# First mixer: four places of roundings and rests reordered, two norm weights spread by TensorE

### What is the reference?

```python
for l in range(2):
    h = rmsnorm(x, norm_mix[l])
    # l == 0: forgetting attention and differential attention share one input and one output projection
    # l == 1: sliding-window attention with sinks
    x = x + (mixer_fox_diff if l == 0 else mixer_swa)(h, ...)
    h = rmsnorm(x, norm_ffn[l])              # the two norm weights of the change
    x = x + peer_ffn(h, ...)                 # product keys pick 8 x 16 experts of 16384 for each token:
                                             # sum over picks of softmax * gelu(u[e] . h) * v[e]
return rmsnorm(x, norm_final)
```

### What does the change do?

Order of work: in the blocks 4 (KF) and 5 (VF), the rounding on ScalarE and the rest on VectorE of a quarter become separate items, "hi" and "lo", which may stand at different places of the list; quarter 1 of block 3 moves up. Norm weights: both rows come as one row of 8 KB on one partition, TensorE multiplies it with a row of ones into four banks, and ScalarE copies these to `gain`. `gain` no longer shares its place with `mix`, and the scratch for descriptors of the indirect DMA is halved to make room. Of the 24 transposes at TensorE's start 6 stay.

```diff
@@ -65,7 +65,7 @@
 RING = 3
 SBUF_ALIGN = 32
 
-SCRATCH = 8192
+SCRATCH = 4096
 
 SPLIT = [at for at in BLOCK if at[0] == "in" and at[1] == 0]
 SPLITS = {at: m for m, at in enumerate(SPLIT)}
@@ -145,13 +145,21 @@
     return [("split", m, q) for q in quarters or range(QUARTERS)]
 
 
+def roundings(m, *quarters):
+    return [("hi", m, q) for q in quarters]
+
+
+def rests(m, *quarters):
+    return [("lo", m, q) for q in quarters]
+
+
 FIRST = [("squares",), ("root",)] + split(1, 0, 1) + [("in", KD, 0), ("in", KD, 1), ("f",), ("both", VD, 0), ("rope", KD, 0)] + split(1, 2)
 FIRST += [("rope", KD, 1), ("fT",), ("lam",), ("abs",)] + split(1, 3) + [("logs",), ("both", VD, 1)] + split(2, 0) + [("in", VD, 0)]
-FIRST += split(2, 1, 2, 3) + [("log",), ("in", VD, 1), ("T", KD, 0), ("T", KD, 1)] + split(3, 0) + [("in", QD, 0), ("rope", QD, 0)] + split(3, 1)
+FIRST += split(2, 1, 2, 3) + [("log",), ("in", VD, 1), ("T", KD, 0), ("T", KD, 1)] + split(3, 0, 1) + [("in", QD, 0), ("rope", QD, 0)]
 FIRST += [("begin", QF, 0)] + split(3, 2, 3) + [("exp table",), ("T", QD, 0), ("masks",)] + split(4, 0) + [("in", QF, 0)] + split(4, 1)
-FIRST += [("step", 0), ("cum",)] + split(4, 2) + [("begin", KF, 0), ("step", 1)] + split(4, 3) + [("in", KF, 0), ("T", QF, 0), ("step", 2)]
-FIRST += split(5, 0) + [("bias",), ("begin", KF, 1), ("T", KF, 0), ("step", 3)] + split(5, 1) + [("in", KF, 1), ("T", KF, 1), ("begin", VF, 0)]
-FIRST += split(5, 2) + [("step", 4)] + split(5, 3) + [("in", VF, 0), ("step", 5)]
+FIRST += roundings(4, 2, 3) + [("step", 0)] + rests(4, 2, 3) + [("cum",), ("begin", KF, 0), ("step", 1), ("in", KF, 0), ("T", QF, 0)]
+FIRST += roundings(5, 0) + [("step", 2)] + rests(5, 0) + [("begin", KF, 1), ("T", KF, 0)] + roundings(5, 1, 2) + [("bias",), ("step", 3)]
+FIRST += rests(5, 1, 2) + [("in", KF, 1), ("begin", VF, 0), ("T", KF, 1)] + roundings(5, 3) + [("step", 4)] + rests(5, 3) + [("in", VF, 0), ("step", 5)]
 FIRST += [("begin", VF, 1), ("step", 6), ("in", VF, 1), ("step", 7), ("step", 8), ("begin out", 0), ("step", 9), ("mixT", 0)]
 FIRST += [("begin out", 1), ("step", 10), ("outs", 0, 0, 4), ("mixT", 1), ("outs", 1, 0, 2), ("outs", 0, 4, C), ("outs", 1, 2, C)]
 
@@ -296,7 +304,7 @@
         h_rows = sb("h_rows", [P, D])
         h_t = sb("h_t", [P, TT, C, P])
         x_first = h_t.rearrange("p a c t -> p (a c t)").rearrange("p (h a c t) -> p h a c t", h=2, a=TT, c=C // 2)
-        gain = sb("gain", [P, 2, D])
+        gain, mix = sb("gain", [P, DEPTH, D]), sb("mix", [P, D])
         keys = sb("keys", [P, DEPTH, LISTS, KEYS])
         ring = sb("ring", [P, RING, C * COLS])
         slots = sb("slots", [P, SLOTS * 2 * D])
@@ -366,7 +374,7 @@
         bias_f, sub_gain = masks_in[:, CM["f_bias"]], masks_in[:, CM["subln"]]
         lam_in = masks_in[:, CM["lam"]].rearrange("p (a e) -> p a e", a=4)
         pr = part(2, T)
-        mix = gain[:, 0, :]
+        gain_rows, ones = k_t.rearrange("p k t -> p (k t)")[0:1], gate_l[0:1, 0, :]
 
         part = pool_of(slots, SLOTS * 2 * D)
         k_two, v_own = part(KV_HEADS, 2, HD), part(KV_HEADS, HD)
@@ -414,7 +422,7 @@
         logit_masks_in = sem("logit_masks_in")
         scan_in = sem("scan_in")
         gates_in = sem("gates_in")
-        gain_in = [sem(f"gain_in{k}") for k in range(2)]
+        gain_in, ones_ready, gain_spread, gain_ready = (sem(name) for name in ("gain_in", "ones_ready", "gain_spread", "gain_ready"))
         gain_part_in = sem("gain_part_in")
         x_part_ready = sem("x_part_ready")
         keys_in = sem("keys_in")
@@ -492,6 +500,10 @@
 
             return ps_lg[:, :, k % 2 * T:(k % 2 + 1) * T]
 
+        def spread_bank(n):
+
+            return (ps_lg, ps_tr)[n // 2][:, n % 2, :]
+
         def slot(i):
             s = i % SLOTS * 2 * D
             return slots[:, s:s + D], slots[:, s + D:s + 2 * D]
@@ -515,10 +527,7 @@
         @block.sync
         def _(sp):
             sp.dma_start(cf[:], consts).then_inc(consts_in, 16)
-
-            def load_gain(k):
-                place = (k + 1) % 2
-                sp.dma_start(gain[:, place, :], gains[k].partition_broadcast(P)).then_inc(gain_in[place], 16)
+            sp.dma_start(gain_rows, gains[0:DEPTH].rearrange("k d -> (k d)").unsqueeze(0)).then_inc(gain_in, 16)
 
             def load_turned(half):
                 sp.dma_start(x_first[:, half].rearrange("p a c t -> p (a c t)"), x_t[half]).then_inc(x_t_in[half], 16)
@@ -551,12 +560,7 @@
             sp.dma_start(masks_in[:, 0:CM_KEPT], masks[:, 0:CM_KEPT]).then_inc(logit_masks_in, 16)
             load_block(4)
             load_block(5)
-            load_gain(0)
             for n in LOAD_ORDER[6:LATE_BLOCK]:
-                if n == BLOCK["in", 1, 0]:
-
-                    sp.wait_ge(mix_turned, 1)
-                    load_gain(1)
                 load_block(n)
                 if n == BLOCK["out", 0, 0]:
                     sp.dma_start(keys[:, 1], keys_t[1]).then_inc(keys_late, 16)
@@ -579,6 +583,7 @@
 
         @block.gpsimd
         def _(pool):
+            pool.memset(ones, 1.0).then_inc(ones_ready, 1)
             pool.memset(q_pad, 0.0).then_inc(zeroed, 1)
             pool.wait_ge(consts_in, 16)
             pool.tensor_copy(fold[:].rearrange("p (n t) -> p n t", n=COPIES),
@@ -792,11 +797,17 @@
                         src = (xo, x_rest)[tt]
                         squares(src[:, half * COLS:(half + 1) * COLS], tt and 2 * DEPTH + 1, half)
 
+            for n in range(2 * DEPTH):
+                act.wait_ge(gain_spread, n + 1)
+                copy(gain[:, n // 2, n % 2 * COLS:(n % 2 + 1) * COLS], spread_bank(n)).then_inc(gain_ready, 1)
+                if n == 1:
+                    rows_hi(*H_SPLIT[0])
             for q, at in enumerate(H_SPLIT):
-                rows_hi(*at)
+                if q:
+                    rows_hi(*at)
                 split_hi(0, q)
             for item in FIRST:
-                if item[0] == "split":
+                if item[0] in ("split", "hi"):
                     split_hi(*item[1:])
                 elif item[0] == "in":
                     take_rows(*item[1:])
@@ -1144,14 +1155,14 @@
                     to = xo[:, half * COLS:(half + 1) * COLS]
                     dve.tensor_tensor(to, to, ps_lg[:, half, :], ALU.add).then_inc(x_new, 1)
 
-            def before_peer(l, place, loads):
+            def before_peer(l):
 
                 k = 2 * l + 1
                 for half in range(2):
                     turned_out(k, 0, half)
                 row_root(k)
-                dve.wait_ge(gain_in[place], 16 * loads)
-                normed(h_rows[:], xo[:], k, place).then_inc(h_done, 1)
+                dve.wait_ge(gain_ready, 2 * DEPTH)
+                normed(h_rows[:], xo[:], k, l).then_inc(h_done, 1)
                 dve.wait_ge(h_done, l + 1)
 
             dve.wait_ge(consts_in, 16)
@@ -1166,7 +1177,7 @@
                     rows_lo(0, tt, half)
                     split_lo(0, 2 * half + tt)
             for item in FIRST:
-                if item[0] == "split":
+                if item[0] in ("split", "lo"):
                     split_lo(*item[1:])
                 elif item == ("root",):
                     row_root(0)
@@ -1188,7 +1199,7 @@
                     gate_operands()
                 elif item[0] == "step":
                     attention_step(item[1])
-            before_peer(0, 1, 1)
+            before_peer(0)
             peer(0)
 
             for half in range(2):
@@ -1213,7 +1224,7 @@
             link(dve.tensor_tensor(den1, den1, sink_e, ALU.add))
             link(dve.reciprocal(rden1, den1))
             dve.tensor_tensor(p1, ex1, rden1.unsqueeze(2).to_broadcast([P, KV_HEADS, P]), ALU.mult).then_inc(probs_ready, 1)
-            before_peer(1, 0, 1)
+            before_peer(1)
             peer(1)
 
             dve.wait_ge(gain_part_in, 16 * COPIES)
@@ -1518,8 +1529,12 @@
                     ins.then_inc(pick_used, 1)
 
             pe.wait_ge(consts_in, 16)
-            skipped = ("split", "squares", "root", "rope", "abs", "lam", "logs", "log", "masks", "bias", "exp table")
-            for _ in range(24):
+            skipped = ("split", "hi", "lo", "squares", "root", "rope", "abs", "lam", "logs", "log", "masks", "bias", "exp table")
+            pe.wait_ge(ones_ready, 1)
+            pe.wait_ge(gain_in, 16)
+            for n in range(2 * DEPTH):
+                pe.matmul(spread_bank(n), ones, gain_rows[:, n * COLS:(n + 1) * COLS], start=True, stop=True).then_inc(gain_spread, 1)
+            for _ in range(6):
                 pe.transpose(ps_pv[:, 0:P], ident, ident)
             for item in FIRST:
                 if item[0] in skipped:
```

### What does the profiler show before the change?

How to read it: one execution, slowest core, us unless ns; L and a number is a source line. 1 busy time by engine, 2 the same in 40 slices (tenths; PEclk the granted TensorE clock), 3 DMA queues, 4 the chain that set the end, 5 groups by cost and what they waited for, 6 DMA issues and landing times.

```text
span 708.6 us, 6146 instructions; the slowest of 8 cores (696.2 to 708.6 us)
## 1 busy us (share of the span) xinstructions
PE 475.4 (67%) x1873; PEld 241.5 (34%) x1873; DVE 370.0 (52%) x959; ACT 250.4 (35%) x703; POOL 174.3 (25%) x171
## 2 busy tenths in 40 slices
PE   6997799989747657567487386396666886432332
PEld 5775565885212222122132131141222543200000
DVE  4674530773374474564653743834433428738443
ACT  4685341143242332342242243332232342524222
POOL 1000000303414324323233243152330003253430
PEclk9998999999989989979979979889999998555555
DMA  9997779798999999999999999999999996999993
GB/s 252 318 327 213 200 248 301 255 322 265 321 338 330 339 332 327 338 336 334 331 328 334 325 324 333 338 333 331 345 331 339 335 320 219 303 340 339 341 338 141
DMA packets 29216, 218.97 MB, mean 309 GB/s; under 512 B 3328, under 2 KB 3840, under 8 KB 6016
## 3 DMA queue, kind: packets, MB, share of 16 engines
q0 software_dynamic: 23040, 167.78, 70.6%
q1 hardware_dynamic: 6048, 50.74, 22.6%
q10 hardware_dynamic: 96, 0.07, 0.0%
HBM read 218.44 MB, written 0.13 MB: 308 GB/s over the span
## 4 chain that ended last, share of the span: by engine, by line
DMA 41%; PE 29%; DVE 13%; issue 8%; ACT 7%; POOL 1%; another core or an unknown queue 0%; SPq 0%; POOLq 0%; ACTq 0%; DVEq 0%
DMA slots<-uv,route 38%; PE ps_lg L1514 10%; PE ps_mm L1456 4%; DMA ring<-w 3%; PE ps_mm L1344 2%; ACT L768 1%; PE ps_mm L1286 1%; PE ps_mm L1280 1%; PE ps_mm L1283 1%; PE ps_lg L1509 1%; DVE product L1119 1%; ACT diag L772 1%; ACT w_hi L638 1%; PE ps_mm L1467 1%; POOL slots L604 1%
## 5 line engine op out<-in xcount | busy, mean ns | idle before, releaser
L1514 PE MATMUL ps_lg<-slots,diag 128*128 128x512 f32 x512 | 257.1, 644 | 134.4 <-ACT diag L772 131.2
L1119 DVE SCALAR_TENSOR_TENSOR product<-slots,h_rows 128x1024 bf16<-128x1024 f32 x160 | 194.2, 1225 | 234.9 <-DMA slots<-uv,route 234.8
L604 POOL DMA_INDIRECT slots<-uv,route x160 | 169.9, 1062 | 456.2 <-PE ps_lg L1514 257.8
L1514 PEld LDWEIGHTS ps_lg<-slots,diag 128*128 128x128 f32 x512 | 96.9, 202 | 292.5 <-ACT diag L772 198.8
L768 ACT ACTIVATE gates<-dots 128x1 f32<-128x1 f32 x160 | 32.0, 200 | 254.6 <-DVE product L1119 254.5
L1509 PE MATMUL ps_lg<-slots,diag 128*32 128x256 f32 x256 | 32.5, 617 | 63.6 <-ACT diag L772 59.7
L772 ACT ACTIVATE diag<-cf,gates 128x128 f32<-128x128 f32 (+1 forms) x160 | 61.7, 385 | 5.2
L769 ACT ACTIVATE gates<-gates,route 128x1 f32<-128x1 f32 x160 | 47.1, 294 | 5.2
L1509 PEld LDWEIGHTS ps_lg<-slots,diag 128*32 128x32 f32 x256 | 6.9, 140 | 89.6 <-ACT diag L772 84.3
L931 DVE TENSOR_TENSOR w_lo<-ring,w_hi 128x1024 fp32r<-128x1024 f32 x24 | 29.0, 1224 | 16.2 <-ACT w_hi L638 15.9
L638 ACT ACTIVATE w_hi<-ring 128x1024 fp32r<-128x1024 f32 x24 | 24.9, 1054 | 3.9 <-DMA ring<-w 3.9
(11 more groups left out here) (215 smaller groups left out, 504.4 us busy)
## 6 DMA issues: line engine op xcount, KB each, us to landing
ring<-w SPq DMA_DIRECT2D x13, 2048.0 KB, 12.4
ring_behind<-w SPq DMA_DIRECT2D x5, 2048.0 KB, 19.9
ring<-w SPq DMA_DIRECT2D x8, 512.0 KB, 14.0
slots<-uv,route POOLq DMA_INDIRECT x160
keys<-keys_t SPq DMA_DIRECT2D x2, 1024.0 KB, 15.8
slots<-w SPq DMA_DIRECT2D x1, 2048.0 KB, 13.7
h_t<-x_t SPq DMA_DIRECT2D x2, 512.0 KB, 7.8
gain<-gains SPq DMA_DIRECT2D x2, 512.0 KB, 11.6
```

The lines of the kernel that those rows point to most:

```text
L604: pool.indirect_dma_start(out=slots[:, s * 2 * D:(s + 1) * 2 * D], out_offset=None, in_=uv[l], in_offset=bass.IndirectOffsetOnAxis(ap=idx[ ...
L1119: dve.scalar_tensor_tensor(out=product[:, k % 2, :], in0=slot(i)[0], scalar=1.0, in1=h_rows[:], op0=ALU.mult, op1=ALU.mult, accum_out=dots ...
L1514: ins = pe.matmul(ps_lg[:, half, :], diag[:, i % DIAGS, :], slot(i)[1][:, half * COLS:(half + 1) * COLS], start=(k == 0), stop=(k == PICKS ...
```

### How fast was the old version?

| what | before |
|---|---|
| time, median of 3 runs | 711.41 us (710.41 to 730.34) |
| profiled execution: time | 710.57 us |
| profiled execution: span of the slowest core | 708.6 us |
| spans of the 8 cores | 696.2 to 708.6 us |
| PE / DVE / ACT / POOL busy | 67% / 52% / 35% / 25% of the span |
| DMA: gathers (q0) | 167.78 MB, 70.6% of 16 engines' span |
| DMA: direct loads (q1) | 50.74 MB, 22.6% |
| HBM over the span | 308 GB/s |

### Did it help?

Faster: a run takes 1.0% less time than it did.

The changed kernel takes 703.14 us (median of 4 runs, 702.46 to 705.3), the kernel before 711.03 us beside it (4 runs, 710.41 to 730.34): a ratio of 0.9899, 95% interval 0.9876 to 0.9923. In another set of runs the ratio was 0.9854 (0.9829 to 0.9880).

The account below looks back on a forecast made before the run. From about 160 us the kernel was taken as bound by the gathers of expert rows, DMA engines 99% busy. 711.4 - 6.2 (order) - 0.8 (loads) + 0.4 (start) = 704.8 us, range 699.5 to 709.5.

Parts of the forecast that it names:

- That time saved in the mixer reaches the end: First mixer: it sets when the DMA-bound gathers begin, so time saved there should reach the end whole.
- The order, counted as 6.2 us: First mixer: roundings moved ahead save 5.2 us at the first hole and 1 us more, 6.2 together.
- The first of the two holes: TensorE at 60.56 us, after waiting 2.82 us for a rounding behind exponentials; closing it, with half the clock's loss, saves 5.2 us.
- The second, 2.6 us idle and as much clock: TensorE at 77.25 us, after waiting 2.59 us for a copy of rows behind a rounding; counted as 1 us saved.
- a ring of three engines: Rest of the first mixer's attention steps: a ring through three engines takes part of the later saving, leaving 1 us.
- the first term: First mixer: closing the hole at 60.56 us, with about half the clock's loss, saves 5.2 us.
- Half of the clock's loss: TensorE from 60 to 80 us: granted clock 0.76 costs about 4.8 us; about half goes with the first hole.
- The start, counted as 0.4 us: Kernel start: an extra issue ahead of the first weights costs about 0.4 us; spreading and copies end before 9.8 us.
- 1 MB less to load, counted as 0.8 us: Norm weights: each half takes 1.6 us; the first lands in slack, half of the second counts, saving 0.8 us.
- The halved scratch for descriptors: Gathers: fewer in flight; if each of the 160 lost 0.1 us, the time would be about 721 us.

Follow-up runs that it names:

- third set of runs: The changed kernel, unaltered, run again against the kernel before on another chip: 696.16 to 700.85 us in five runs, ratio 0.9854.

### Why was the prediction right in the time, and wrong in three of its terms?

The main cause: the new order of the roundings took away 7.2 us in which TensorE waited for ScalarE in the first mixer, three waits of 4.6 us for roundings and one of 2.6 us for a copy that stood behind a rounding. With the new order alone, everything else as before, the time fell by 10.7 us (from 701.6 to 690.9 us, means of undisturbed runs on one chip), at least as much as with the whole change (7.9 us, from 711.03 to 703.14, and 1.5% in a third set of runs). The norm weights' new way is not needed for the gain.

- **That time saved in the mixer reaches the end.** The forecast said so since the DMA engines are 99% busy in the gathers behind it. With the order alone the mixer ended 10.2 us earlier and the mean core 10.3 us. With the whole change not all of it arrived: 8.3 us at the mixer's end and 6.5 us at the end, in the mean of the 8 cores of the profiled executions, and 9.0 and 7.4 us in the third set of runs. On core 1, the slowest, it was 9.9 us at the mixer's end, 8.9 at the sum of layer 0 and 7.9 at the end. One part of this last loss can be seen: the 32 records of the second mixer's output product took 5.34 us, at a granted clock of 0.81 in that stretch, in the kernel before 3.64 us at 1.00. The rest stays open.
- **The order, counted as 6.2 us, gave 10.** This is the step that failed. The first of the two holes was set at 2.8 us idle and 2.4 us of clock. The second, 2.6 us idle and as much clock, was cut to 1 us, because the attention steps were thought to be a ring of three engines that would take the rest. With the order in block KF alone the mixer ended 5.3 us earlier, close to the first term. The rest of the order gave another 4.9 us (10.2 - 5.3), against 4.1 us of waits that it took away: 2.6 us for the copy, and 1.5 us for a rounding of block 5, which the forecast had not listed. So the ring took nothing that shows. Nor do these waits close by themselves: with the order in block KF alone both stood there unchanged.
- **Half of the clock's loss.** The forecast took 4.8 us of lost full-speed work from the slowest core. On that core TensorE was at the lower of its two levels behind the holes (granted clock 0.50 from 60 to 64 us). But cores 2 and 5 had the same waits and stayed at 1.00, and in the mean of the 8 cores the clock from 50 to 90 us was 0.94, which is an estimated 2.4 us (0.06 x 40). Two measurements agree with that. With 42 transposes that nobody reads in the holes the granted clock stayed at 1.00, and the old order gained 2.5 us in the mixer, 1.1 us in the mean core, and in the whole time nothing: a ratio of 1.0036 (0.9984 to 1.0089). And on cores 2 and 5 of the kernel before the mixer took 108.1 us from its first product to its last copy, on the cores with the new order alone 100.4 us: 7.7 us less, about the waits of 7.2 us alone. So the forecast's 2.4 us came out in size, partly by luck: it was meant as one hole's share on the slowest core, and it was the loss behind both holes in the mean core. Why less of it shows at the end stays open. Waits of 7.2 us and a clock of 2.5 us make 9.7 of the 10.2 us. On levels, the Trainium skill, "TensorE: Matmul & The Clock Gate", section "What's actually happening", says that the gate lets through half or all pulses of a 2.4 GHz clock; the trace agrees, with products 0.43 and 0.23 us apart.
- **The start, counted as 0.4 us, cost more.** The 0.4 us were for one more DMA issue. The spreading and the copies themselves were put at nothing, as they would be over before the first quarter of weights arrives at 9.8 us. The spreading lasted from 3.9 to 11.1 us, the last copy ended at 11.7 us, the first rounding stood behind it, and the first product started 1.4 us later in the mean of the cores. With the old order and the new norm weights, cores 4 to 7 took 2.2 us more. That only 6 of the 24 transposes were left at the start was not run apart from it. The step that failed is the overlap: four products of one row were taken to fit into some 6 us, and they took 7.2 us, as each leaves two records of 0.9 us. The Trainium skill, "FP8 and Floating Point Precision", section "TensorE Precision Notes", says that true float32 takes four passes through the array; the trace agrees, with 1.8 us for each product of 512 columns here (7.2 / 4), against 0.43 us for one single-pass product at the lower level.
- **1 MB less to load, counted as 0.8 us.** With the new order and no loads at all the mean core took 684.6 us, with them 683.8: nothing that shows. That the loads ran where the queue had slack is the forecast's reason for the first of them; why the second cost nothing was not looked into.
- **The halved scratch for descriptors.** The forecast named it as the way to a slower kernel. The first seven gathers went out one behind the other, some 1.2 us apart in both kernels, and the time from the first issue to the sum of layer 0 on core 1 was 419.0 us before (552.6 - 133.6) and 420.0 us after (543.7 - 123.7). No limit shows.

The time fell into the range because the order gave 4 us more than counted, and the start and the loads together some 2 us less. These errors have opposite signs and partly cancel, and that is luck: for the order alone the same counting would have been 4 us off. The seven issues, first in the kernel before, then in the changed one, from GpSimd's timeline:

```profile
133.57 1.11 POOL L604 DMA_INDIRECT slots<-uv,route  x1 [129.91 <-DVE route L1047]
134.95 0.94 POOL L604 DMA_INDIRECT slots<-uv,route  x1 [0.27 <-issue]
...
140.99 0.94 POOL L604 DMA_INDIRECT slots<-uv,route  x1 [0.27 <-remote]
```

```profile
123.69 1.11 POOL L609 DMA_INDIRECT slots<-uv,route  x1 [119.81 <-DVE route L1058]
125.07 0.94 POOL L609 DMA_INDIRECT slots<-uv,route  x1 [0.27 <-issue]
...
131.11 0.94 POOL L609 DMA_INDIRECT slots<-uv,route  x1 [0.27 <-PE ps_mm L1509]
```

### What carries over to other kernels?

Where three engines work through one list in order, look in the waits of the busiest one for work of another engine that could have been done earlier, and move that ahead of the item that makes the other engine wait; add up all the waits that the move takes away, the small ones too, before taking anything off for a ring. Price a low clock behind a hole apart from the hole: filling the hole with idle products kept the clock up and gained almost nothing at the end. Read the clock on all cores first, as the slowest can be the one that lost most. Work put "in the shadow" of the first load needs a price from a row of the same type and clock, counted per instruction and not per record; here it was 7.2 us, and it came out of the shadow.

### What did the runs show that was not expected?

The records of the first 20 us name a granted clock of 1.00 in the changed kernel while its products ran at the half rate: the eight records of the spreading took 7.2 us, 0.9 us each, and the first products of the weights started 0.43 us apart, until 15.4 us, where it became 0.23. The stretches of 4 us of the changed kernel:

```profile
4.00:8.00 4.00, 4.00 (x5) 1.73 (x6) 0.01 (x1) 0.88 (x2) 0.00 (x0) 1.00 0.93 199
8.00:12.00 4.00, 4.00 (x9) 1.64 (x8) 1.97 (x3) 2.41 (x5) 0.00 (x0) 1.00 0.97 291
12.00:16.00 4.00, 3.75 (x12) 2.76 (x11) 3.30 (x4) 2.14 (x3) 0.00 (x0) 1.00 1.02 297
```

Also, the kernel before took 711.0, 701.6 and 707.5 us in the three sets of runs, the second and third of which were on two different chips: they differ about as much as the change is worth. So times were compared only within a set. The mixer's ends had to be compared with the one profile of the kernel before, from the first set; that they agree with the times of the mean core to within 1.6 us is what speaks for them.
